# Two-layer hybrid network on one core: attention scores of heads h and h + 4 computed on the upper and lower 64 rows of TensorE, keys of both groups in one tile

**Profile.** One profiled execution on the slowest core, in us unless ns is written; L12 is line 12 of the kernel. 1 busy time (PEld: TensorE's weight loads), 2 busy tenths in 40 slices (PEclk: granted clock), 3 DMA queues, 4 the chain that ended last, 5 costly groups with the idle time before them and its releaser, 6 DMA issues.

```text
span 3993.3 us, 52039 instructions
## 1 busy us (share of the span) xinstructions
PE 3773.1 (94%) x22082; PEld 3043.1 (76%) x22082; DVE 2163.7 (54%) x3219; ACT 1497.0 (37%) x2555; POOL 104.9 (3%) x132
## 2 busy tenths in 40 slices
PE   8888899799999999999999999999998999999998
PEld 6678588676876777877777887888777778878886
DVE  6844635656443566467565445434565554454345
ACT  5733324135322344343355323323434453232233
POOL 0022000100000000000001000000000010000000
PEclk9999999899999999999999999999999999999999
DMA  3100123022231222323200132232232002322322
GB/s 138 58 3 3 54 85 106 16 74 79 101 113 51 79 89 80 101 88 104 86 1 17 64 97 96 93 101 88 94 102 65 1 17 85 98 94 88 102 88 81
DMA packets 90956, 297.52 MB, mean 75 GB/s; under 512 B 10083, under 2 KB 12643, under 8 KB 90212
## 3 DMA queue, kind: packets, MB, share of 16 engines
q1 hardware_dynamic: 88848, 286.50, 21.8%
q10 hardware_dynamic: 1876, 7.71, 0.5%
HBM read 292.07 MB, written 2.10 MB: 74 GB/s over the span
## 4 chain that ended last, share of the span: by engine, by line
PE 81%; DVE 12%; ACT 5%; issue 1%; POOL 1%; DMA 0%; SPq 0%; DVEq 0%; ACTq 0%; POOLq 0%
PE ps L612 20%; PE ps L614 20%; PE ps L613 20%; PE ps L1173 3%; PE ps L1192 3%; DVE wlo L2044 2%; ACT whi L1328 2%; PE ps L1183 2%; DVE ftm L2060 1%; PE ps L754 1%; PE ps L638 1%; PE ps L747 1%; PE ps L759 1%; PE ps L640 1%; PE ps L639 1%
## 5 line engine op out<-in xcount | busy, mean ns | idle before, releaser
L2044 DVE TENSOR_TENSOR wlo<-wraw,whi 128x1024 fp32r<-128x1024 f32 (+5 forms) x603 | 664.0, 1103 | 1293.3 <-ACT whi L1328 1287.7
L1328 ACT ACTIVATE whi<-wraw 128x1024 fp32r<-128x1024 f32 (+5 forms) x603 | 578.1, 959 | 1302.7 <-PE ps L614 1220.0
L612 PE MATMUL ps<-HH,whi 128*128 128x512 f32 x1816 | 722.7, 398 | 9.2 <-DVE HL L2623 4.7
L614 PE MATMUL ps<-HH,wlo 128*128 128x512 f32 x1816 | 709.6, 391 | 0.0
L613 PE MATMUL ps<-HL,whi 128*128 128x512 f32 x1816 | 709.6, 391 | 0.0
L612 PEld LDWEIGHTS ps<-HH,whi 128*128 128x128 f32 x1816 | 343.0, 189 | 91.5 <-DVE HL L2623 8.1
L613 PEld LDWEIGHTS ps<-HL,whi 128*128 128x128 f32 x1816 | 342.8, 189 | 77.1 <-issue 6.3
L614 PEld LDWEIGHTS ps<-HH,wlo 128*128 128x128 f32 x1816 | 342.4, 189 | 72.4
L612 PE MATMUL ps<-HBh,whi 128*128 128x512 f32 x752 | 298.8, 397 | 6.8 <-DVE HBl L2623 6.3
L613 PE MATMUL ps<-HBl,whi 128*128 128x512 f32 x752 | 294.2, 391 | 0.0
L614 PE MATMUL ps<-HBh,wlo 128*128 128x512 f32 x752 | 294.2, 391 | 0.0
(11 more groups left out here) (636 smaller groups left out, 6464.1 us busy)
## 6 DMA issues: line engine op xcount, KB each, us to landing
wraw<-in_w_ff SPq DMA_DIRECT2D x88, 512.0 KB, 3.5
wraw<-in_w_bg SPq DMA_DIRECT2D x48, 512.0 KB, 3.5
wraw<-in_ffn_up SPq DMA_DIRECT2D x44, 512.0 KB, 3.2
wraw<-in_w_z SPq DMA_DIRECT2D x36, 512.0 KB, 3.2
wraw<-in_w_gate SPq DMA_DIRECT2D x32, 512.0 KB, 3.2
wraw<-in_w_br SPq DMA_DIRECT2D x32, 512.0 KB, 3.2
wraw<-in_w_rw SPq DMA_DIRECT2D x26, 512.0 KB, 3.3
wraw<-in_w_mam SPq DMA_DIRECT2D x24, 512.0 KB, 3.2
```

What stands on the lines that cost most here:

```text
L612: MM(b[0:m, :], hi[:, k, c0:c0 + m], x[0], start=(start and k == 0), stop=False)
L614: ins = MM(b[0:m, :], lo[:, k, c0:c0 + m], x[0], start=False, stop=(stop and k == n - 1))
L1328: ACTV(W.pair_of(n)[0], W.raw_of(n), ACT.Copy).then_inc(*up("act", "whi", n))
L2044: TT(l, W.raw_of(n), h.bitcast(F32), SUB).then_inc(*up("dve", "wlo", n))
```

**Timings so far.**

| | before |
|---|---|
| time, median of 3 runs (lowest to highest) | 3993.53 us (3991.91 to 3997.42) |
| the profiled execution's own time | 3995.15 us |
| its span in the profile | 3993.3 us |
| TensorE busy (matmuls) | 3773.1 us, 94% |
| VectorE busy | 2163.7 us, 54% |
| ScalarE busy | 1497.0 us, 37% |
| share of TensorE in the chain that ended last | 81% |
| mean granted TensorE clock | 0.977 of full speed |

**Task.**

```python
S, heads, groups, dh = 512, 8, 2, 64
def nsa_attention(q, kc, vc, ks, vs, kw, vw, gate_logits, ...):
    ...
    s = einsum('bqgrd,bgqkd->bgrqk', qc, kb).astype(float32) * scale      # selected keys
    p_sel = masked_softmax(s, m_sel[:, :, None])
    o_sel = einsum('bgrqk,bgqkd->bqgrd', p_sel.astype(dt), vb)
    ...
    s = einsum('bqgrd,bkgd->bgrqk', qc, kwc).astype(float32) * scale      # window of 512
    ...
    return gc[..., 0:1] * o_cmp + gc[..., 1:2] * o_sel + gc[..., 2:3] * o_win

def swa_sink_attention(q, k, v, sinks):                                   # band of 128
    ...
    s = einsum('bnqgrd,bnkgd->bngrqk', qb, kb).astype(float32) * (dh ** -0.5)
    s = where(mask[None, :, None, None], s, NEG_INF)
    p = softmax(concatenate([s, sink], axis=-1), axis=-1)[..., :-1]
    o = einsum('bngrqk,bnkgd->bnqgrd', p.astype(v.dtype), vb)
```

**Patch.** The keys of both groups now stand in one tile, group 0 in rows 0 to 63 and group 1 in rows 64 to 127, with no zeros. The scores of heads h and h + 4 are computed one behind the other, each with its 64 rows of queries and keys, into two banks; both masks follow. The order of heads becomes 0, 4, 1, 5, 2, 6, 3, 7, in groups of two; a second step may be taken for heads of earlier groups, and the probabilities get four buffers instead of three. The zero fills are gone, and the rotated keys are added in one addition of 128 rows. The latent attention keeps groups of one head.

```diff
--- before.py
+++ after.py
@@ -266,13 +266,16 @@
 def attention_steps(jobs):
 
 
+
+
     line, side = [], []
     n = 0
 
-    def turn():
-        if len(line) > 2 and line[-3][3] == 1:
-            line[-3][3] = 2
-            yield ("second", *line[-3][:3])
+    def turn(n=0):
+        x = next((x for x in line if x[3] == 1 and x[2] < n - len(x[0]["order"]) // 8), None)
+        if x:
+            x[3] = 2
+            yield ("second", *x[:3])
         if len(line) > 4:
             yield from third(line.pop(0))
         yield from beside()
@@ -293,11 +296,15 @@
     for job in jobs:
         side.extend([nm, 0, k] for nm, k in job.get("beside", ()))
         yield ("begin", job)
-        for h in range(8):
-            yield ("first", job, h, n)
-            line.append([job, h, n, 1])
-            n += 1
-            yield from turn()
+        for group in job["order"]:
+            group = [(h, n + i) for i, h in enumerate(group)]
+            n += len(group)
+            yield ("scores", job, group)
+            for h, i in group:
+                yield ("first", job, h, i)
+                line.append([job, h, i, 1])
+            for _ in group:
+                yield from turn(group[0][1])
     while line:
         x = next((x for x in line if x[3] == 1), None)
         if x:
@@ -467,9 +474,7 @@
                 with ExitStack() as c3:
                     ZT = tiles(sb(c3, "ZT", 10 * S))
                     kc, vc, aq, bq = ZT[0], ZT[1], ZT[2:6], ZT[6:10]
-                    KPALL = sb(c3, "KPALL", 6 * S)
-                    kp4 = KPALL.rearrange("p (g j n) -> p g j n", g=2, j=3)
-                    KP = [[kp4[:, g, j, :] for g in range(2)] for j in range(3)]
+                    KP = tiles(sb(c3, "KP", 3 * S))
                     VT = sb(c3, "VT", 1024).rearrange("p (c n) -> p c n", c=4)
                     VG = sb(c3, "VG", 608).rearrange("p (c n) -> p c n", c=4)
                     KCM, VBD, RTC = sb(c3, "KCM", 64), sb(c3, "VBD", 512), sb(c3, "RTC", 64)
@@ -551,6 +556,11 @@
         def out_rows(name):
             return {"a": Yx[name[1]][0:4], "b": Yx[name[1]][4:8], "c": OCx[name[1]]}[name[3]]
 
+        def half(t, g):
+            return t[64 * g:64 * g + 64, :]
+
+        HALVES = [[h, h + 4] for h in range(4)]
+
         def nsa_jobs(l):
             jobs = []
             for qb in range(4):
@@ -559,16 +569,16 @@
                 nb = 128 * (qb + 1) - k0
                 common = dict(qb=qb, qs=qs, needs=[("dve", "rope", "z%d" % l, 12)],
                               vneeds=[("dve", "vt", l, 3), ("act", "zt", l, 3)],
-                              pb=OCx[l][0:3], pt=ptA)
+                              pb=OCx[l], pt=ptA)
                 for n in range(2):
                     jobs.append(dict(
-                        common, key=("f%d" % n, l, qb), nk=128 * (qb + 1), k0=0, mask=128, extra=0, s=smA[len(jobs) % 3],
-                        q=lambda h: aq[h % 4], k=lambda h, n=n: KP[n][h // 4],
+                        common, key=("f%d" % n, l, qb), nk=128 * (qb + 1), k0=0, mask=128, extra=0, s=smA[len(jobs) % 3], order=HALVES,
+                        q=lambda h: half(aq[h % 4], h // 4), k=lambda h, n=n: half(KP[n], h // 4),
                         v=lambda h, kb, n=n: VT[:, kb, 128 * n + 64 * (h // 4):128 * n + 64 * (h // 4) + 64],
                         beside=[(("cmp", l, qb), 5)] if n else [], then=[(("out", l, qb, "a"), 3)] if n else []))
                 jobs.append(dict(
-                    common, key=("sw", l, qb), nk=nb, k0=k0, mask=nb, extra=1, s=smA[len(jobs) % 3],
-                    q=lambda h: bq[h % 4], k=lambda h: KP[2][h // 4],
+                    common, key=("sw", l, qb), nk=nb, k0=k0, mask=nb, extra=1, s=smA[len(jobs) % 3], order=HALVES,
+                    q=lambda h: half(bq[h % 4], h // 4), k=lambda h: half(KP[2], h // 4),
                     v=lambda h, kb, k0=k0: VG[:, k0 // 128 + kb, 64 * (h // 4):64 * (h // 4) + 64],
                     then=[(("out", l, qb, "b"), 3)]))
             return jobs
@@ -577,7 +587,7 @@
             st = "la%d" % l
             needs = [("dve", "rope", st, 5), ("act", "up", st, "k", 3), ("pool", "kpe", l)]
             return [dict(qb=qb, qs=slice(128 * qb, 128 * qb + 128), needs=needs, vneeds=[("act", "cv", st, 3)], pb=pbL, pt=ptL, key=("ml", l, qb),
-                         nk=128 * (qb + 1), k0=0, mask=128, extra=0, s=smL[qb % 3], q=lambda h: QH[h], k=lambda h: KH[h],
+                         nk=128 * (qb + 1), k0=0, mask=128, extra=0, s=smL[qb % 3], order=[[h] for h in range(8)], q=lambda h: QH[h], k=lambda h: KH[h],
                          v=lambda h, kb: CV[:, kb, 64 * h:64 * h + 64], beside=[] if qb else [(("vp", l), 5)], then=[(("out", l, qb, "c"), 3)])
                     for qb in range(4)]
 
@@ -1164,28 +1174,29 @@
                 for what, *x in attention_steps(jobs):
                     if what == "begin":
                         banks[x[0]["key"]] = bank("ob", *x[0]["key"], hold=True)
-                    elif what == "first":
-                        job, h, i = x
-                        nk, qs, k0 = job["nk"], job["qs"], job["k0"]
-                        b = bank("sc", *job["key"], h)
+                    elif what == "scores":
+                        job, group = x
+                        nk, qs, k0, m = job["nk"], job["qs"], job["k0"], job["mask"]
+                        b = {h: bank("sc", *job["key"], h) for h, _ in group}
                         for s in due("pe", *job["needs"]):
                             pe.wait_ge(*s)
-                        MM(b[:, 0:nk], job["q"](h)[:, qs], job["k"](h)[:, k0:k0 + nk], start=True, stop=False)
-                        m = job["mask"]
-                        ins = MM(b[:, nk - m:nk], identB, mask2[:, 256 - m:256], start=False, stop=True)
-                        ins.then_inc(*up("pe", "sc", *job["key"], h))
+                        for h, _ in group:
+                            MM(b[h][:, 0:nk], job["q"](h)[:, qs], job["k"](h)[:, k0:k0 + nk], start=True, stop=False)
+                        for h, _ in group:
+                            ins = MM(b[h][:, nk - m:nk], identB, mask2[:, 256 - m:256], start=False, stop=True)
+                            ins.then_inc(*up("pe", "sc", *job["key"], h))
                     elif what == "second":
                         job, h, i = x
                         b = bank("pt", *job["key"], h)
                         for s in due("pe", ("act", "pb", *job["key"], h)):
                             pe.wait_ge(*s)
                         for kb in range(job["nk"] // 128):
-                            ins = TR(b[:, 128 * kb:128 * kb + 128], job["pb"][i % 3][:, 128 * kb:128 * kb + 128], C("ident"))
+                            ins = TR(b[:, 128 * kb:128 * kb + 128], job["pb"][i % len(job["pb"])][:, 128 * kb:128 * kb + 128], C("ident"))
                         ins.then_inc(*up("pe", "pt", *job["key"], h))
                     elif what == "third":
                         job, h, i = x
                         ob = banks[job["key"]]
-                        for s in due("pe", ("dve" if h % 2 else "act", "pc", *job["key"], h), *job["vneeds"]):
+                        for s in due("pe", ("dve" if i % 2 else "act", "pc", *job["key"], h), *job["vneeds"]):
                             pe.wait_ge(*s)
                         nkb = job["nk"] // 128
                         for kb in range(nkb):
@@ -1194,7 +1205,7 @@
                         ins.then_inc(*up("pe", "pv", *job["key"], h))
                     elif what == "end":
                         PS.let("ob", *x[0]["key"])
-                    else:
+                    elif what == "side":
                         side(*x)
 
             def nsa(l):
@@ -1865,7 +1876,7 @@
                         b = PS.of("sc", *key)
                         for need in due("act", ("dve", "mx", *key)):
                             act.wait_ge(*need)
-                        ins = ACTV(job["pb"][i % 3][:, 0:nk], b[:, 0:nk], ACT.Exp, bias=s[:, h:h + 1],
+                        ins = ACTV(job["pb"][i % len(job["pb"])][:, 0:nk], b[:, 0:nk], ACT.Exp, bias=s[:, h:h + 1],
                                    accum_out=s[:, 8 + h:9 + h])
                         ins.then_inc(*up("act", "pb", *key))
                         PS.free(("sc", *key), ("act", "pb", *key))
@@ -1873,7 +1884,7 @@
                             for need in due("act", ("dve", "sx", *job["key"])):
                                 act.wait_ge(*need)
                             ACTV(s[:, 16:24], s[:, 16:24], ACT.Exp).then_inc(*up("act", "ex", *job["key"]))
-                    elif what == "second" and x[1] % 2 == 0:
+                    elif what == "second" and x[2] % 2 == 0:
                         job, h, i = x
                         nk, key = job["nk"], (*job["key"], h)
                         for need in due("act", ("pe", "pt", *key)):
@@ -2815,8 +2826,6 @@
                 st = "z%d" % l
```

(6 more changed lines are left out.)

**After the run.** Run time stayed within half a per cent, down by 0.35%.

| | before | after |
|---|---|---|
| time, median | 3995.54 us (9 runs, 3990.82 to 3999.01) | 3981.41 us (9 runs, 3977.72 to 3986.19) |
| ratio, 95% interval | | 0.9965 (0.9955 to 0.9975) |
| profiled execution: time, span | 3995.15, 3993.3 us | 3986.19, 3984.4 us |
| mean granted TensorE clock | 0.977 | 0.972 (0.972 to 0.974 in the nine runs) |

A forecast was written before the change was run, and what follows sets the result against it. TensorE was taken to bound the attention at long prefixes. Pairs save 41 us, row changes take back 9, short prefixes 6, VectorE gains 2: -28 us, so 3965 us, range 3950 to 3984.

The forecast's parts named there:

- the 28 that were forecast: Sparse and window attention of both layers: total forecast saving in us, after all additions and deductions.
- TensorE sets the pace in the attention at long prefixes: Sparse and window attention, long prefixes: TensorE busy 78.45 of 82 us from 2040 us on, 36.48 of 42 before.
- A pair saves about 40% of its scores: Score matmuls of both layers, 102 us in all: two 64-row matmuls side by side save about 40%, or 41 us.
- A change of row form costs about 0.1 us a pair: TensorE at each of 96 pairs: starting a pair about 0.1 us later takes back 9 us.
- the sum: Both layers' attention: 41 us saved by pairs, 9 and 6 taken back, 2 gained on VectorE; -28 us.
- 6 us struck for short prefixes: Attention at short prefixes: TensorE also waits there, so some 6 us of the saving are struck.
- 2 us gained on VectorE: VectorE loses four zero fills and six half-height additions, mostly beside TensorE's work: 2 us saved.
- the clock of the rows: Profile rows behind the score durations: 0.91 us at 512 keys, 0.70 at 384, 0.49 at 256, applied to both layers.
- The other side: Paired scores queue on VectorE and ScalarE; TensorE waits 0.4 us more at 96 pairs, 38 us back, time 4004 us.

**Why the prediction was half right: the pairs saved about what was forecast, a lower clock and the new order took about half of it back.**

**Main cause of the measured 14 us (ratio 0.9965, 0.9955 to 0.9975).** By the timed runs, half rows took 18 us off and the new order of heads, run alone over 128 rows, added 4 (ratio 1.0011, 1.0001 to 1.0020). Two half-row matmuls side by side need about 60% of the time of two full ones, which at full clock takes 25 us off the two attentions; but work in half rows left TensorE at 1.2 instead of 2.4 GHz for 69 us of them where the kernel before spent 32, and in the traces that gave 12.6 us back. That half rows lower the clock is shown by four kernels that differ in two things only, with the spans of both attentions added, one profiled execution each:

| | clock as it comes | clock held up by unread matmuls |
|---|---|---|
| scores over 128 rows, in pairs | 371.4 us, 33 at half clock | 371.6 us, 7 at half clock |
| scores over 64 rows, in pairs | 358.8 us, 69 at half clock | 346.4 us, 3 at half clock |
| what half rows save | 12.6 us | 25.2 us |

The left column is the changed kernel and the one with its order alone; the right one adds 26 unread BF16 matmuls at the start of each attention and two behind each pair in the first two query blocks. The kernel before took 369.0 us and the changed one 358.8, so the trace accounts for 25.2 - 12.6 - 2.4 (the order) = 10.2 us; its other stages ran as before within the scatter of some 3 us between executions.

The 12.6 us are more than a typical execution pays, for the changed kernel's trace is of an execution 4.8 us above the median of its nine. The whole times point the same way, 23 us for half rows with the clock held and 18 without, but this difference of 5 us is not told from nothing. That the lower clock is no matter of one execution is plain: its mean over an execution was 0.972 to 0.974 in the nine of the changed kernel, 0.974 to 0.978 in 38 of the kernel before and 0.975 to 0.979 in ten with the order alone. What that costs can be estimated: over 82 timed executions of seven of these kernels, all but the one with half rows one head at a time, 0.001 less of mean clock went with 2.3 to 3.3 us more of time, each kernel taken about its own mean and the line fitted one way or the other. The changed kernel's mean lies 0.0033 below that of the kernel before, so the clock costs it some 8 to 11 us by this estimate; with the order's 4 us that is about the 14 us by which the gain fell short of the 28 that were forecast.

Point by point:

- *TensorE sets the pace in the attention at long prefixes.* Right. From pair to pair the chain runs through TensorE alone at 384 and 512 keys, 2.97 and 3.84 us, where two heads took 3.42 and 4.50 before.
- *A pair saves about 40% of its scores.* Right: 1.82 us became 1.06 at 512 keys, 1.40 became 0.84 at 384 and 0.98 became 0.63 at 256. The Trainium skill, TensorEngine Tiling (Array Packing), section Key Properties, says that different tiles can load weights and multiply in parallel, and the trace agrees: four records of a pair fit into 0.84 us.
- *A change of row form costs about 0.1 us a pair.* Right in size. It shows at the masks, which go back to 128 rows: 0.22 us for two where each took 0.06 before, 0.10 us more. The same section of the Trainium skill says that a change of tiling mode drains the engine, and the trace is consistent with it.
- *The rest of the sum: 6 us struck for short prefixes, 2 us gained on VectorE.* Too coarse to be judged one by one. Together the sum gave 26 us for the pairs; with the clock held up 25.2 were measured in the traces and 23 by the timed ratios.
- *The sum took both sides at the clock of the rows.* This is the step that failed. Its durations came from stretches with a granted clock of 1.00 and were applied to the whole attention, whose clock was 0.95 before and became 0.90 and 0.88. That change has no term in the sum; it cost 12.6 us in the traces and some 8 to 11 in a typical execution by the estimate above. In the changed kernel the clock was still at 0.50 from 1984 to 2000 us, with TensorE busy without a gap for the first 8 of them; with the same order over 128 rows it rose after some 8 us.
- *The other side named was a queue on VectorE and ScalarE that would cost 38 us.* The mechanism exists and is small, but the sum gave the order no cost at all, as TensorE's idle time was held to leave room for it. With the order alone the kernel took 4000.06 us (ratio 1.0011, 1.0001 to 1.0020), about 4 us more than before, 2.4 of them in the spans of the attentions; its scores waited 2.8 us for exponentials in the first layer.

The cause in the other direction: with half-row scores one head at a time, so that no two of them run side by side, the two attentions ran at a mean clock of 0.53 and 0.65 although TensorE was busy 98% and 97% of the time, and the kernel took over 4117 us. The Trainium skill, TensorE: Matmul & The Clock Gate, Part 1, says that the clock follows how busy the engine has been and that activity releases the throttle. Taken as busy time of the records, that rule does not fit here, and the measurement decides: the same scores over 128 rows, with TensorE busy for a smaller share of the time (145.55 of 160 us), ran at a mean clock of 0.95.

What stays open: a kernel with full rows in the two short query blocks and half-row pairs in the long ones halved the time at the lower clock and took 7.6 us off the attentions in its trace against that of the changed kernel, but its time (3978.85 us, ratio 0.9963, 0.9949 to 0.9976) can't be told from the changed kernel's. Nor was it tried whether unread matmuls in the later query blocks, or fewer of them, give more.

**What to carry to other kernels.**

Read the granted clock of the stretch that a change acts in, and ask whether the clock will stay: a change that makes TensorE's work lighter can cost part of its gain there. Two half-row matmuls side by side in different banks are worth about 40% of their time, but half-row work that stands alone can cost more than the zeros it replaces. To price such a change, compare both forms with the clock held up and as it comes; the difference of the two is the clock's share. Take it from an execution near the median time: the one profiled here lay 4.8 us above it and overstated that share.

**What the runs showed of the hardware that was not expected.**

- Half-row FP32 matmuls one at a time, between full-row transposes and products, kept TensorE at its lower clock for about 271 of 288 us while it was busy 281.74 us. The same work over zero-padded rows ran at a mean clock of 0.95.
- Holding the engine busy for the 4.6 us ahead of the stage kept the clock up for a few us only: with 26 unread matmuls there the mean clock was 0.91 and 0.92 and the time 3981.98 us. Two more unread full-row matmuls behind each of 24 pairs a layer brought it to 0.99 and 1.00.
